# Order of the stores and of the first value tiles around the scan inputs of a hybrid diffusion step

## What was changed

In the first stage, SyncE stores the key tiles and the kernel blocks at the head of a block, ahead of the stores of Wop and of the feature block; in the last block the store of Q (`q_out(15)`) also comes ahead of these two. TensorE projects value tile 0 after scan input 0 and tiles 1 to 3 after scan input 1, and each later scan input is followed by the tile two further on; ScalarE evicts tiles 0 to 3 before it waits for the store of Q, once Q 15 has been made. SyncE stores these four tiles together.

```diff
@@ TensorE
-    for blk in range(16):
+    s5_x(0)
+    tok("v", 0, 0)
+    s5_x(1)
+    for i in range(1, 4):
+        tok("v", 0, i)
+    for blk in range(2, 16):
         s5_x(blk)
-        tok("v", blk // 12, blk % 12)
-    for i in range(16, 24):
+        tok("v", (blk + 2) // 12, (blk + 2) % 12)
+    for i in range(18, 24):
         tok("v", i // 12, i % 12)
@@ ScalarE
     q.wait_ge("Kop", 15)
+    q.wait_ge("Qp", 15)
+    for i in range(4):
+        tok("v", 0, i)
     for i in range(18, 24):
         q.wait_ge("tkw", i)
     q.wait_ge("sQ", 14)
     q.wait_ge("sQ", 15)
-    for blk in range(16):
+    xf(0)
+    xf(1)
+    for blk in range(2, 16):
         xf(blk)
-        tok("v", blk // 12, blk % 12)
-    for i in range(16, 24):
+        tok("v", (blk + 2) // 12, (blk + 2) % 12)
+    for i in range(18, 24):
         tok("v", i // 12, i % 12)
@@ SyncE
+    def q_out(b):
+        q.wait_ge("Qp", b)
+        for i in range(2):
+            e.dma_start(out=dr["s_opQ"][:, 4 * b:4 * b + 4, i, :], in_=K.PQ[b % 2][2 + i]).then_inc(*dma.up(f"sQ{b % 2}", "sQ", b))
+
     for b in range(16):
         if b == 15:
             w_op(0)
+        if b >= 8:
+            for tt in range(3 * (b % 4), 3 * (b % 4) + 3):
+                tok_out("k", (b - 8) // 4, tt)
+        if b % 4 == 0 and b:
+            k_out(b // 4 - 1)
+        if b == 15:
             w_op(1)
+            q_out(15)
         q.wait_ge("Wop", b, 0)
         q.wait_ge("Wop", b, 1)
         e.dma_start(out=dr["s_opW"][:, 4 * b:4 * b + 4], in_=K.Wop).then_inc(*dma.up("sW", "sW", b))
         fm_out(b, dr["ks" if b >= 8 else "qs"][b % 8])
-        if b >= 8:
-            for tt in range(3 * (b % 4), 3 * (b % 4) + 3):
-                tok_out("k", (b - 8) // 4, tt)
-        q.wait_ge("Qp", b)
-        for i in range(2):
-            e.dma_start(out=dr["s_opQ"][:, 4 * b:4 * b + 4, i, :], in_=K.PQ[b % 2][2 + i]).then_inc(*dma.up(f"sQ{b % 2}", "sQ", b))
-        if b % 4 == 0 and b:
-            k_out(b // 4 - 1)
+        if b < 15:
+            q_out(b)
...
-        tok_out("v", blk // 12, blk % 12)
-    for i in range(16, 24):
+        if blk >= 2:
+            tok_out("v", (blk + 2) // 12, (blk + 2) % 12)
+        elif blk:
+            for tt in range(4):
+                tok_out("v", 0, tt)
+    for i in range(18, 24):
         tok_out("v", i // 12, i % 12)
```

## The computation

```python
proj = h @ pe['w_in']
u_a, z_a, q, k, v, z_b = jnp.split(proj, [...], axis=-1)
# S5, for each direction d
xr = jnp.einsum('blgn,gpn->blgp', uf, bbr)
xi = jnp.einsum('blgn,gpn->blgp', uf, bbi)
...
_, _, hr, hi = lax.associative_scan(_ssm_combine, (arb, aib, xr, xi), reverse=(d == 1), axis=1)
y = y + jnp.einsum('blgp,gnp->blgn', hr, c_re[d]) - jnp.einsum('blgp,gnp->blgn', hi, c_im[d])
...
new_k.append(k_ctx)
new_v.append(v_ctx)
```

## Where the time went without the edit

| what | before |
| --- | --- |
| median of 3 runs | 1666.68 us (1665.48 to 1668.85) |
| the profiled execution's own time | 1670.71 us |
| its span on the slowest core (core 2) | 1669.0 us |
| spans of the eight cores | 1649.5 to 1669.0 us |
| TensorE busy | 1326.5 us (79%) |
| VectorE busy | 1108.7 us (66%) |
| ScalarE busy | 799.3 us (48%) |
| DMA | 192.36 MB, mean 115 GB/s |

### One profiled run, no edit

One profiled execution on the slowest core, in us unless ns is written; L12 is line 12 of the kernel. 1 busy time (PEld: TensorE's weight loads), 2 busy tenths in 40 slices (PEclk: granted clock), 3 DMA queues, 4 the chain that ended last, 5 costly groups with the idle time before them and its releaser, 6 DMA issues.

```text
span 1669.0 us, 25751 instructions; the slowest of 8 cores (1649.5 to 1669.0 us)
## 1 busy us (share of the span) xinstructions
PE 1326.5 (79%) x8576; PEld 720.0 (43%) x8576; DVE 1108.7 (66%) x1877; ACT 799.3 (48%) x1429; POOL 87.0 (5%) x122
## 2 busy tenths in 40 slices
PE   0179999699699966866777777599499999999994
PEld 0055545343354455344555544344245544444441
DVE  5569886899258754778888888578512225555587
ACT  4524434323333376388888888546633332222211
POOL 0000000000120003000111110000000000000000
PEclk9979999787788998989999999799699999999997
DMA  7762536363998368670333332133800353242153
GB/s 168 186 102 70 120 108 125 133 184 123 213 263 192 109 183 224 146 130 22 67 68 68 68 66 55 54 106 136 172 1 1 90 138 85 94 125 76 63 164 114
DMA packets 91361, 192.36 MB, mean 115 GB/s; under 512 B 23376, under 2 KB 51928, under 8 KB 83552
## 3 DMA queue, kind: packets, MB, share of 16 engines
q1 hardware_dynamic: 68608, 138.92, 26.0%
q0 software_dynamic: 22624, 51.79, 19.5%
HBM read 180.22 MB, written 59.10 MB: 143 GB/s over the span
## 4 chain that ended last, share of the span: by engine, by line
PE 47%; DVE 22%; ACT 11%; issue 10%; DMA 5%; SPq 4%; DVEq 1%; POOL 0%; ACTq 0%; POOLq 0%
PE m_ps L546 5%; PE m_ps L704 5%; ACT m_X L1051 5%; PE m_ps L781 5%; PE m_ps L534 4%; PE m_ps L408 4%; DVE m_X L1368 4%; PE m_ps L794 3%; PE m_ps L801 3%; PE m_ps L593 2%; ACT m_Y L841 2%; SPq L1922 2%; DVE m_nmx L1511 2%; PE m_ps L741 2%; DVE m_stats L1227 2%
## 5 line engine op out<-in xcount | busy, mean ns | idle before, releaser
L841 ACT ACTIVATE m_Y<-m_ps 128x512 bf16<-128x512 f32 (+6 forms) x395 | 226.2, 603 | 202.3 <-PE m_ps L704 78.4
L1511 DVE TENSOR_REDUCE m_nmx<-m_ps 128x1 f32<-128x1280 f32 x128 | 189.9, 1485 | 20.0 <-PE m_ps L593 19.0
L1051 ACT ACTIVATE m_X<-m_ps,m_nmx 128x1280 bf16<-128x1280 f32 x128 | 169.9, 1327 | 26.4 <-DVE m_nmx L1511 21.4
L1368 DVE TENSOR_TENSOR m_X<-m_Y 128x1024 f32<-128x1024 f32 x128 | 151.0, 1221 | 17.3 <-DMA s_opQ<-m_X 10.7
L841 ACT ACTIVATE m_X<-m_ps 128x512 f32<-128x512 f32 (+6 forms) x178 | 78.9, 456 | 157.2 <-PE m_ps L534 52.5
L593 PE MATMUL m_ps<-m_X 128*128 128x512 bf16 (+1 forms) x384 | 92.7, 350 | 64.3 <-ACT m_X L1051 61.9
L408 PE MATMUL m_ps<-m_H,m_wr 128*128 128x512 bf16 x384 | 101.7, 421 | 1.6 <-ACT m_H L865 1.6
L534 PE MATMUL m_ps<-m_wr,m_H 128*128 128x512 bf16 x384 | 100.1, 421 | 0.0
L610 PE MATMUL m_ps<-m_identb,m_X 128*128 128x128 bf16 x704 | 97.3, 223 | 2.8 <-ACT m_X L841 1.3
L704 PE MATMUL m_ps<-m_H,m_wr 128*128 128x512 bf16 x384 | 88.5, 392 | 8.0 <-ACT m_H L865 6.3
L546 PE MATMUL m_ps<-m_H,m_wr 128*128 128x512 bf16 x384 | 89.1, 398 | 0.0
(11 more groups left out here) (247 smaller groups left out, 2563.7 us busy)
## 6 DMA issues: line engine op xcount, KB each, us to landing
m_X<-wfp SPq DMA_DIRECT2D x16, 1024.0 KB, 4.9
m_X<-xin SPq DMA_DIRECT2D x24, 512.0 KB, 4.6
m_wr<-wmod POOLq DMA_DIRECT2D x12, 1024.0 KB, 14.7
m_wr<-win_e POOLq DMA_DIRECT2D x12, 1024.0 KB, 15.6
s_opW<-m_Y SPq DMA_DIRECT2D x16, 512.0 KB, 3.2
s_opQ<-m_X SPq DMA_DIRECT2D x32, 256.0 KB, 4.1
m_Y<-s_opW SPq DMA_DIRECT2D x16, 512.0 KB, 8.4
m_wr<-win_o POOLq DMA_DIRECT2D x8, 1024.0 KB, 10.5
```

What stands on the lines that cost most here:

```text
L841: e.activation(out=out, in_=in_, func=AF.Copy, scale=scale).then_inc(*q.up(*label))
L1051: e.activation(out=K.Pm[i % 2][m], in_=K.bank(3 * m, 3)[:, 0:1280], func=AF.Exp, bias=K.nmx[:, c:c + 1], scale=1.0, accum_out=K.Z[:, h % 2 ...
L1368: e.tensor_tensor(out=t.rearrange("q (g k m) -> q g k m", k=16, m=16), in0=tab[:, gs, :].unsqueeze(3).to_broadcast([128, 4, 16, 16]), in1= ...
L1511: e.reduce_max(out=K.nmx[:, c:c + 1], in_=K.bank(3 * m, 3)[:, 0:1280], axis=AX.X, negate=True).then_inc(*q.up("nm", i, m))
```

## Measured

New time over old: 0.9974, so close to no change.

The changed kernel takes 1663.02 us in the median of 10 runs, the kernel before, run beside it, 1667.54 us: 4.5 us less, a ratio of 0.9974 with a 95% interval of 0.9965 to 0.9983. The forecast was 1658 us. The medians take in every run, the ratios and intervals leave out those in which the cores of one die ran slower at a lower granted clock (one of the changed kernel's ten, 1730 us). The profiled execution of the changed kernel took 1662.87 us; its slowest core is now core 4.

What follows compares the result with a forecast made beforehand. The prediction took VectorE and TensorE by turns to bound the first stage, and the scan what follows. It summed 3 us (first stage) and 5.5 us (join) to 8.5 us gained, so 1658 us, range 1648 to 1667.

Steps and rivals of the forecast that it cites:

- First stage, 3 us: First stage: storing kernel blocks at the head gains 3 us; most of ScalarE's 36.1 us of waits is slack.
- The join, 5 to 6 us: Between first stage and scan inputs: earlier token and last operator stores bring the third scan input 5 to 6 us earlier.
- the DMA engines to be idle when the key tiles leave: At the join: the token stores leave about 8 us earlier, while the DMA engines are idle.
- The two extra value tiles: TensorE before the third scan input: two value tiles more, 2.27 us each, fill the pause.
- the distance from the third to the sixteenth input stays: Scan inputs: third to last stays 13 value tiles apart, so the scan gains 5 to 6 us, not the two tiles too.
- The scan as the bound: Behind the join: the scan is what counts, its last step starting at 590.1 us; it gains the 5 to 6 us.
- The way to slower, a lower clock for longer without the pause: TensorE, join: losing its rest keeps the clock lower longer; 24 tiles cost 13 us, giving 1671 us; slower 0.11.

## Review

### Why the prediction was wrong: the join was priced by one store, and the weights and the two added tiles were not counted

The prediction had three steps: 3 us from the first stage, 5 to 6 us from the join between the stage and the scan inputs, and both passed on in full by the scan. Measured are 4.5 us (ratio 0.9974, 0.9965 to 0.9983) where it said 8.5; the time, 1663.0 us, lies inside the range that it gave, 1648 to 1667, and the gain is about half. The first and the third step held, the second failed.

**Main cause of the measured outcome.** The stores of the kernel blocks, moved to the head of the fifth, ninth and thirteenth block, free ScalarE from waits of up to 16.4 us for them. In the step from the thirteenth to the fourteenth block that wait had reached VectorE, the stage's pacemaker, and the step falls from 20.1 to 18.0 us. With all stores of the first stage reordered, the last three key tiles among them, and the last Q store and the value tiles left as they were, the kernel took 1664.22 us against 1669.64 us, a ratio of 0.9973: the gain of the whole change. With the kernel blocks' stores alone moved it took 1665.17 us (0.9981, interval 0.995 to 1.0012, so by the slowest core alone not shown); the mean over its eight cores is 3.9 us lower than before, with a standard error of about 1.0, and its step is the same 18.0 us. All eight cores of the four kernels with these stores moved have 18.0 us there, the two kernels without it 18.8 to 21.6 us.

**First stage, 3 us: right.** The prediction took most of ScalarE's 36.1 us of waits for slack, because VectorE had only some 5 us of idle time behind them. Of these waits 24.7 us vanished on the slowest core, and the stage, from the first block's to the last block's Q, became 2.9 us shorter (290.7 to 287.8 us, mean of the eight cores). The wait that stayed, 11.4 us, stands beside a pause of VectorE for a Q store (9.9 us) and costs nothing of its own.

**The join, 5 to 6 us: the step that failed.** The prediction read from the trace that the third scan input waits for the evictions, and these for the last Q store; that by an earlier issue of that store and of the key tiles the input would come 5 to 6 us earlier. The issues did move (the Q store from 426.9 to 420.1 us, the key tiles from 424.9 to 413.3 us), and the waits of TensorE for evictions between the first and the sixteenth input fell from 10.2 to 2.3 us (mean of the cores). But measured from the first input, the third came 0.6 us earlier and the sixteenth 0.9 us.

Two things took the place of that wait. One is the weight blocks, whose waits in this stretch grew from 2.3 to 6.7 us on the mean core (from 1.4 to 13.6 us between the two slowest). In the kernel before, the third weight block already landed within 0.5 us of the third input's start on all eight cores, together with the evictions, so an earlier Q store alone could gain about 1 us there, not 5; in the changed kernel that block landed 1.9 us earlier, counted from the first input. The other is the two added value tiles. On the mean core the wait for evictions before the third input fell by 8.7 us; TensorE's work there grew by 4.6 us and its wait for weights by 3.5 us, which leaves 0.6. The prediction had named both facts, the full DMA engines and the third weight block that has to land too, and then priced the gain by the Q store. It also took the DMA engines to be idle when the key tiles leave; their share was 0.41 on core 2 of the kernel before, from 412 to 425 us.

With the join alone changed (the value tiles, the last three key tiles and the last Q store) and the first stage in its old order, the kernel took 1668.55 us (ratio 0.9987, 0.9963 to 1.0011). With 2.2 MB of output stores left out of the changed kernel the distance from the first to the sixteenth input fell from 53.9 to 47.6 us and the time to 1658.0 us (0.994 of the kernel before). So what has to be moved sets much of the join's length. The order is not without effect: with the stage's stores alone reordered, the last three key tiles ahead and no tile added, the third input came 14.0 us after the first, 2.2 us sooner than in the kernel before (one execution each).

The Trainium skill, in "DMA: Bandwidth & Descriptors", section "Issuing engines are not separate DMA queues", says that transfers of SyncE and GpSimd end up on the same 16 engines and interleave. The trace agrees: on the changed kernel's slowest core the engines' share is 1.16 over the whole stretch, with 16 copies of value tiles by GpSimd (13.9 us to landing in the median) among SyncE's transfers (9.9 us for the weights).

**The two extra value tiles: a term put at nothing that was not.** The prediction had them fill the pause before the third input. On cores 3 and 4 they did; there the input waits 3.7 and 9.0 us for its weights behind them. On cores 0, 1, 2, 5 and 6 the weights had landed 1.3 to 3.5 us before, and the input came 1.3 us after the last of the tiles, when ScalarE had evicted it and scan input 0. Three tiles take 5.3 us there at the full clock and 7.5 to 7.7 us at a granted clock of 0.70 (cores 1, 2 and 6). How much the kernel would gain without the two was not measured. That the distance from the third to the sixteenth input stays held: 38.6 and 38.3 us.

**The scan as the bound: right.** From the sixteenth input to the scan's last operation it takes 106.8 to 107.0 us in all six kernels profiled, and the inputs' 4.9 us arrive at the scan's end as 4.9 us.

**The way to slower, a lower clock for longer without the pause: not seen.** The prediction feared that the pause was TensorE's rest, and that with a shorter one the clock would stay lower. From the first to the sixteenth input the granted clock was 0.74 on the slowest core of before and 0.89 on that of after. Where the changed kernel still waits, the clock is low behind the wait: from 441.4 to 446.5 us on core 4 it was 0.50, the lower of the two levels (1.2 GHz). The price of this way, 13 us for 24 tiles, set the duration of a slow tile (2.27 us) against the distance between the starts of two quick ones (1.73 us); duration against duration (2.27 and 1.89 us) it is 9 us.

Not shown is why the first stage's order alone gained as much as the whole change, or more (5.4 against 4.5 us in the medians of two series of runs). The two tiles that it does not add before the third input would fit. The intervals overlap, and a small loss by the join's order can't be excluded.

### What to carry to other kernels

When a wait ends with a transfer in a stretch where the DMA engines are full, add up everything that has to land before the next step, not only the transfer that is named: an earlier issue moves the wait to the next transfer, here from the Q store to the weights. The name that a profile gives to a wait is that of one releaser; look up when each of the awaited transfers landed. And work that is put into a pause costs nothing only as long as the pause: here two tiles went into a pause of some 10 us that the same change shortened. A reordering of stores paid where the DMA engines were not full (share 0.54 from 270 to 420 us) and a buffer was released late, as with the kernel blocks, and then only as much as the engine that sets the pace stood still behind it, here about 3 of 36 us.

### What the runs showed that was not expected

Nine output tiles cut to a sixteenth, 2.2 of 192 MB, took 6.3 us off a stretch of 54 us and 5 us off the kernel's time (1658.0 us, against 1663.02 us of the changed kernel in the first series of runs; by the ratios to the kernel before 5.7 us). At the 273 GB/s of that stretch 2.2 MB are 8.1 us.

The times of one kernel spread more in the second series: the kernel before ranges from 1665.5 to 1671.5 us in the first comparison and in the second mostly from 1664 to 1685 us. The mean over the eight cores is steadier than the slowest core. With the join alone it is 1658.4 us, with the stage's stores alone 1653.8 us, with the kernel blocks alone 1655.9 us, and 1659.8 us for the kernel before, each with a standard error of 0.5 to 0.9 us. That puts the order of the kernels as the medians do.
